# Projections c, h and b of a decoder layer computed as plain weight-stationary tiles among the row products of q, qm and gy

**Profiler page.** The page is one execution under the profiler, slowest core; times in us unless marked ns, Lnnn a source line. Parts: engine busy times, 40 slices in busy tenths (PEclk is TensorE's granted clock), DMA queues, the critical chain, the costliest instruction groups (busy, mean ns, idle before and its releaser), DMA issues.

```text
span 325.2 us, 5266 instructions; the slowest of 8 cores (317.5 to 325.2 us)
## 1 busy us (share of the span) xinstructions
PE 293.9 (90%) x1970; PEld 231.8 (71%) x1970; DVE 262.9 (81%) x475; ACT 193.0 (59%) x322; POOL 28.9 (9%) x38
## 2 busy tenths in 40 slices
PE   0459999899999989999999999889999999999944
PEld 0459995699848985355566755557999899999822
DVE  0555697986599999898987889994378999999984
ACT  0667896972385247476589687644255466667621
POOL 2001664060010110000000000000000000000001
PEclk9969999999999999999999999999699999999995
DMA  6999999880159923999598999999968999999401
GB/s 110 255 286 336 308 347 327 286 303 2 25 192 289 317 84 124 332 329 337 199 363 269 301 322 340 320 319 353 340 243 312 313 327 321 344 344 338 196 2 33
DMA packets 13273, 85.30 MB, mean 262 GB/s; under 512 B 1532, under 2 KB 1660, under 8 KB 3904
## 3 DMA queue, kind: packets, MB, share of 16 engines
q1 hardware_dynamic: 12760, 83.83, 78.0%
q0 software_dynamic: 272, 1.05, 1.0%
q10 hardware_dynamic: 216, 0.09, 0.2%
HBM read 84.70 MB, written 0.26 MB: 261 GB/s over the span
## 4 chain that ended last, share of the span: by engine, by line
PE 40%; DVE 38%; DMA 8%; issue 5%; ACT 4%; SPq 4%; ACTq 0%; DVEq 0%
DVE wlo L1040 20%; PE bank L1181 10%; PE bank L1183 9%; PE bank L1182 9%; DMA x<-x_rows 8%; DVE taps L1145 3%; DVE conv L1154 3%; PE bank L1415 2%; ACT whi L839 2%; PE bank L1221 2%; PE bank L1200 2%; DVE work L1082 2%; PE bank L1436 2%; DVE taps L1140 1%; PE bank L1228 1%
## 5 line engine op out<-in xcount | busy, mean ns | idle before, releaser
L1040 DVE TENSOR_TENSOR wlo<-raw,whi 128x1024 fp32r<-128x1024 f32 (+2 forms) x119 | 136.6, 1189 | 19.6 <-ACT whi L839 19.1
L839 ACT ACTIVATE whi<-raw 128x1024 fp32r<-128x1024 f32 (+2 forms) x120 | 116.4, 1022 | 8.6 <-DMA raw<-panel 5.0
L1228 PE MATMUL bank<-x_t,raw 128*128 128x66 f32 x352 | 55.2, 255 | 1.2 <-DVE x_t L967 0.6
L1228 PEld LDWEIGHTS bank<-x_t,raw 128*128 128x128 f32 x352 | 52.4, 194 | 1.7 <-issue 0.8
L1181 PE MATMUL bank<-whi,xn_hi 128*128 128x256 f32 x128 | 38.1, 297 | 16.0 <-DVE wlo L1031 12.4
L1181 PEld LDWEIGHTS bank<-whi,xn_hi 128*128 128x128 f32 x128 | 25.9, 202 | 16.5 <-issue 12.4
L1182 PE MATMUL bank<-whi,xn_lo 128*128 128x256 f32 x128 | 37.6, 293 | 0.0
L1183 PE MATMUL bank<-wlo,xn_hi 128*128 128x256 f32 x128 | 37.5, 293 | 0.0
L1181 PE MATMUL bank<-whi,xo_hi 128*68 128x512 f32 (+2 forms) x96 | 36.1, 380 | 0.0
L1182 PE MATMUL bank<-whi,xo_lo 128*68 128x512 f32 (+2 forms) x96 | 34.9, 367 | 0.0
L1183 PE MATMUL bank<-wlo,xo_hi 128*68 128x512 f32 (+2 forms) x96 | 34.9, 366 | 0.0
(11 more groups left out here) (210 smaller groups left out, 549.1 us busy)
## 6 DMA issues: line engine op xcount, KB each, us to landing
raw<-panel SPq DMA_DIRECT2D x71, 1024.0 KB, 9.9
raw<-panel SPq DMA_DIRECT2D x4, 512.0 KB, 13.0
x_tok<-x SPq DMA_DIRECT2D x4, 512.0 KB, 18.5
raw<-panel SPq DMA_DIRECT2D x2, 592.0 KB, 21.4
x_feat<-x_features SPq DMA_DIRECT2D x1, 1024.0 KB, 16.6
mem_feat<-mem_features SPq DMA_DIRECT2D x1, 1024.0 KB, 18.9
mem_tok<-mem POOLq DMA_DIRECT2D x1, 1024.0 KB, 11.1
x_feat<-x_features SPq DMA_DIRECT2D x2, 256.0 KB, 8.4
```

What stands on the lines that cost most here:

```text
L839: act.activation(whi[split_at[p] % N_SPLIT][:, sl], raw[place[p]][:, sl], ACT.Copy)\
L1040: dve.tensor_tensor(wlo[at][:, sl], raw[place[p]][:, sl], whi[at][:, sl], ALU.subtract)\
L1228: return pe.matmul(ps[:, c * UPR:(c + 1) * UPR], w[:, k, c * P:(c + 1) * P], x2_t[:, k, :], start=start, stop=stop)
```

**Starting point.**

- measured, median of 3: 324.46 us
- profiled execution, span of its slowest core (core 7): 325.2 us
- spans of the eight cores: 317.5 to 325.2 us
- busy: PE, PEld, DVE, ACT: 293.9, 231.8, 262.9, 193.0 us
- DMA: 85.30 MB, mean 262 GB/s
- PE and DVE busy, 60 to 80 us: 18.64 and 16.02 of 20
- 80 to 100 us: 20.00 and 16.43 of 20
- 100 to 120 us: 18.90 and 19.42 of 20
- 120 to 140 us: 20.00 and 17.90 of 20
- 140 to 160 us: 20.00 and 18.65 of 20
- 160 to 180 us: 20.00 and 16.83 of 20
- 200 to 220 us: 17.71 and 19.57 of 20

**Computes.**

```python
def hybrid_layer(x, mem, ...):
    xn = rmsnorm(x, g_mix)
    proj = xn @ w_in                     # 1024 x 6952 columns
    (b_a, c_a, h_a, q, k, v, qi, ki, wi, qm, gate_logits) = jnp.split(
        proj, np.cumsum(IN_SPLITS)[:-1].tolist(), axis=-1)

    y_a = (b_a * causal_dwconv(c_a * h_a, conv_a_w)) @ w_a_out
    ...
    y_b = dsa_attention(q, k, v, qi, ki, wi) @ w_b_out      # top 128 of 512 keys by the indexer
    ...
    y_m = (softmax(qm . km) @ vm) @ w_m_out                 # 256 memory tokens
    gates = jax.nn.sigmoid(gate_logits.astype(jnp.float32)).astype(x.dtype).reshape(B, T, N_BRANCH, D)
    merged = gates[:, :, 0] * y_a + gates[:, :, 1] * y_b + gates[:, :, 2] * y_m
    x = x + merged @ w_o
    up = causal_dwconv(rmsnorm(x, g_ffn) @ w_up, conv_f_w)
    gate, val = jnp.split(up, 2, axis=-1)
    return x + (jax.nn.silu(gate) * val) @ w_down
```

**Modification.** The panels of c, h and b become whole. Their 96 tiles of 128x128 weights are stationary, with the core's own 68 rows, scaled by their norm factors ahead of it, streaming past; one tile is set behind each of the 96 row products of q, qm and gy ("hosts", which are all split now, 12 products to a panel). The results come out with features on the partitions, so the turns of u and b and their evictions go. The order of panels is new: c, h, b and gy are loaded between k, v, km and vm. Attention units start at vm (0, 0) and not at the end of vm 1, and v 1 carries two top-k rounds to a block. Own factors, their product with the rows (`xo`), and the places and release times of the weight buffers are fitted to that. The order of wa, wy and wm panels changes a little.

```diff
+GUESTS = ("c", "h", "b")
+GUEST_PANELS = [(kind, i) for kind in GUESTS for i in range(2)]
+HOSTS = [("q", 0), ("q", 1), ("qm", 0), ("qm", 1), ("gy", 0), ("gy", 1), ("gy", 2), ("gy", 3)]
+HOSTED, TILES = 12, 16
+
 
 def whole(panel):
 
-    return panel[0] == "up" and panel[1] % 2 == 0 or panel in (("gy", 0), ("gy", 1), ("c", 0), ("c", 1))
+    return panel[0] == "up" and panel[1] % 2 == 0 or panel[0] in GUESTS
 
 
 def plan():
 
-    panels = [(kind, i) for kind in ("k", "qi", "q", "v", "qm", "gy", "km", "vm", "c", "h", "b") for i in range(2)]
-    panels += [("gy", 2), ("gy", 3)] + [(kind, i) for kind in ("ga", "gm") for i in range(4)]
-    panels += [(kind, i) for i in range(2) for kind in ("wa", "wy", "wm")] + [("wo", i) for i in range(4)]
+    panels = [("k", 0), ("k", 1), ("qi", 0), ("qi", 1), ("q", 0), ("c", 0), ("q", 1), ("c", 1), ("v", 0), ("qm", 0), ("h", 0),
+              ("qm", 1), ("v", 1), ("h", 1), ("gy", 0), ("b", 0), ("gy", 1), ("km", 0), ("km", 1), ("gy", 2), ("b", 1),
+              ("gy", 3), ("vm", 0), ("vm", 1)]
+    panels += [(kind, i) for kind in ("ga", "gm") for i in range(4)]
+    panels += [("wa", 0), ("wa", 1), ("wy", 0), ("wm", 0), ("wy", 1), ("wm", 1)] + [("wo", i) for i in range(4)]
     for j in range(FT // 2):
         panels += [("up", 2 * j), ("up", 2 * j + 1)] + [("down", j - LAG)] * (j >= LAG)
     panels += [("down", d) for d in range(FT // 2 - LAG, len(DOWN))]
 
-    at_unit = [("vm", 1), ("c", 0), ("c", 1), ("h", 0), ("h", 1), ("b", 0), ("b", 1), ("gy", 2), ("gy", 3), ("ga", 0)]
+    at_unit = [("vm", 0, 0), ("vm", 0, 1), ("vm", 1, 0), ("vm", 1, 1), ("ga", 0), ("ga", 1), ("ga", 2), ("ga", 3), ("gm", 0),
+               ("gm", 1)]
+    guests_read = {("qm", 0): "c", ("gy", 1): "h", ("gy", 3): "b"}
+    main = [p for p in panels if p[0] not in GUESTS]
...
+    def unit(at):
+        if at in at_unit:
+            u = at_unit.index(at)
+            add(("score", u))
+            later(1, ("exp", u))
+            later(2, ("normalise", u))
+            later(3, ("turn", ("p", u)))
+            later(4, ("av", u))
...
                 product("product", (kind, i, t // 2), t % 2)
-                for _ in range(2 if (kind, i) == ("v", 0) else 1):
+                unit((kind, i, t))
+                for _ in range(2 if kind == "v" else 1):
...
-        elif kind in ("q", "qm", "c", "h", "b"):
+        elif kind in ("q", "qm"):
             product("product", (kind,), i)
             if kind == "q" and i == 1:
                 add(indexer.pop(0))
             elif kind == "qm":
-                add(("features", 5 + 2 * i), ("features", 6 + 2 * i), rounds.pop(0))
-            if kind in ("q", "qm") and i == 1:
+                add(rounds.pop(0))
+            if i == 1:
                 chain((kind,))
-            if (kind, i) == ("h", 1):
-                later(1, ("turn", ("u",)))
-                later(2, ("short conv",))
-            if (kind, i) == ("b", 1):
-                later(1, ("turn", ("b",)), ("short conv low",))
         elif kind[0] == "g":
             product("product", (kind, i // 2), i % 2)
             if kind == "gy" and i < 2:
-                add(rounds.pop(0))
+                add(("features", 5 + 2 * i), ("features", 6 + 2 * i), rounds.pop(0))
         elif kind in ("wa", "wm", "wy"):
...
+        if (kind, i) in guests_read:
+            add(("guest read", guests_read[kind, i]))
+            if (kind, i) == ("gy", 1):
+                add(("short conv",))
+            if (kind, i) == ("gy", 3):
+                add(("short conv low",))
+        unit((kind, i))
...
+    place, free_at = [], [0] * N_RAW + [at[p] for p in (("gy", 0), ("gm", 0), ("gm", 2), ("wa", 0), ("wo", 1), ("ga", 0))]
     for n, p in enumerate(panels):
         place.append(free_at.index(min(free_at)))
-        free_at[place[n]] = at[p] + 1 if whole(p) else at[panels[max(n - 2, 0)]] + (n + 1) / 1000
+        if p[0] in GUESTS:
+            free_at[place[n]] = at[HOSTS[(TILES * GUEST_PANELS.index(p) + TILES - 1) // HOSTED]] + 1
+        else:
+            free_at[place[n]] = at[p] + 1 if whole(p) else at[main[max(main.index(p) - 2, 0)]] + (n + 1) / 1000
...
+        guest_bank = {"c": o_bank, "h": s_bank[1], "b": o_bank}
...
+                elif step == ("guest read", "c"):
+                    act.wait_ge(guest_ready, 2)
+                    act.activation(c_feat[:, :, :], four(guest_bank["c"][:, 0:4 * R], R), ACT.Copy).then_inc(c_read, 1)
...
+                elif kind == "own factors":
+                    n = turn_of[step]
+                    dve.wait_ge(turn_ready, n + 1)
+                    dve.tensor_tensor(xo[:, :, :], xo[:, :, :], t_bank[n % 2][:, 0:R].unsqueeze(1).to_broadcast([P, KD, R]),
+                                      ALU.mult).then_inc(turn_read["dve"], 1)
+                    wait_turn_read(dve, n)
+                    dve.sem_inc(xo_done, 1)
+                elif step == ("guest read", "h"):
+                    dve.wait_ge(guest_ready, 4)
+                    dve.wait_ge(c_read, 1)
+                    dve.tensor_tensor(ubuf[:, :, HALO:HALO + R], four(guest_bank["h"][:, 0:4 * R], R), c_feat[:, :, :],
+                                      ALU.mult).then_inc(h_read, 1)
+                elif step == ("guest read", "b"):
+                    dve.wait_ge(guest_ready, 6)
+                    dve.tensor_tensor(cv[:, 1, :], cv[:, 0, :], guest_bank["b"][:, 0:4 * R], ALU.mult).then_inc(b_read, 1)
...
+                    dve.wait_ge(h_read, 1)
+                    dve.tensor_copy(ubuf[:, :, 0:HALO], ubuf[:, :, HALO + OWN:HALO + R]).then_inc(u_done, 1)
...
-            def own_rows_whole(ps, p, part):
-
-                w = whole_panel(p)
-                pe.wait_ge(raw_landed[place[p]], 16 * filled[p])
+            def guest_tile(g):
+
+                n, c, k = g // TILES, g % TILES // KD, g % KD
+                of, half = GUEST_PANELS[n]
+                p = panel_at[of, half]
+                if g == 0:
+                    pe.wait_ge(xo_done, 1)
+                    wait_bank_read(pe, KEYS - 1)
+                if g == 2 * TILES:
+                    pe.wait_ge(s_read["act"], IH)
+                if g == 4 * TILES:
+                    pe.wait_ge(c_read, 1)
+                if g % TILES == 0:
+                    pe.wait_ge(raw_landed[place[p]], 16 * filled[p])
+                at = (2 * half + c) * R
+                tile = pe.matmul(guest_bank[of][:, at:at + R], whole_panel(p)[:, k, c * P:(c + 1) * P], xo[:, k, :],
+                                 start=k == 0, stop=k == KD - 1)
+                if g % TILES == TILES - 1:
+                    tile.then_inc(guest_ready, 1)
+
+            def own_rows_hosting(ps, a, p, part, host):
+
+                w = split_panel(p)
                 for k in range(4):
-                    last = pe.matmul(ps[0:R, :], xo[:, 4 * part + k, :], w[:, k, :], start=(part, k) == (0, 0),
-                                     stop=(part, k) == (1, 3))
+                    if k % 2 == 0:
+                        wait_piece(pe, p, k // 2)
+                    pe.matmul(ps[0:R, :], a[0][:, k, :], w[0][:, k, :], start=(part, k) == (0, 0), stop=False)
+                    guest_tile(HOSTED * host + 3 * k)
+                    pe.matmul(ps[0:R, :], a[1][:, k, :], w[0][:, k, :], start=False, stop=False)
+                    guest_tile(HOSTED * host + 3 * k + 1)
+                    last = pe.matmul(ps[0:R, :], a[0][:, k, :], w[1][:, k, :], start=False, stop=(part, k) == (1, 3))
+                    guest_tile(HOSTED * host + 3 * k + 2)
                 return last
...
+                elif kind in ("q", "qm", "ga", "gm", "gy"):
                     p = panel_at[kind, 2 * key[1] + part if len(key) > 1 else part]
                     x = [h[:, 4 * part:4 * part + 4, :] for h in (xo_hi, xo_lo)]
-                    if whole(panels[p]):
-                        pe.wait_ge(xo_done, 1)
-                        last = own_rows_whole(ps, p, part)
+                    if panels[p] in HOSTS:
+                        last = own_rows_hosting(ps, x, p, part, HOSTS.index(panels[p]))
                     else:
...
+                    if u == 1:
+                        pe.wait_ge(h_read, 1)
...
+                    if u == 0:
+                        pe.wait_ge(b_read, 1)
```

More of the change, by code:

```diff
@@ L107, in plan @@
         ("features", 3))
-    for p, (kind, i) in enumerate(panels):
+    for p, (kind, i) in enumerate(main):
         if kind == "k":
@@ L133, in plan @@
             add(("copy factors",))
-        if p + N_SPLIT - 1 < len(panels) and not whole(panels[p + N_SPLIT - 1]):
-            add(("split", p + N_SPLIT - 1), ("split low", p + N_SPLIT - 1))
+        if p + N_SPLIT - 1 < len(main) and not whole(main[p + N_SPLIT - 1]):
+            ahead = panels.index(main[p + N_SPLIT - 1])
+            add(("split", ahead), ("split low", ahead))
         if kind == "up" and i % 2 == 1 and i > 1:
@@ L151, in plan @@
                 later(1, ("key factors",))
```

(72 more changed lines are left out.)

17 lines of the change are left out of this document (removed).

**Forecast.** TensorE was taken as the bound where the change acts: 26.2 us removed, 5.6 (gy splits) and 15.4 (96 tiles) added, net 5.2 us less, lasting to the end. Forecast 319.3 us, range 313 to 325.

**Effect.** Run time went up by 5.7%.

The changed kernel takes 342.75 us, the median of 4 runs (341.46 to 344.82), beside 324.25 us for the kernel before: a ratio of 1.0569 with the interval 1.0507 to 1.0631, some 18.4 us slower.

A forecast was written before the change was run, and what follows sets the result against it.

The forecast's parts named there:

- "Spreading the own panels there uses" the idle transfers: Between 73 and 130 us transfers stood nearly idle in several slices; own panels loaded there would use that, no cost given.
- TensorE bounds the kernel where the change acts: From 125 to 192 us waits run through TensorE's matmuls; from 88 to 115 VectorE's chain, TensorE nearly as full; net 5.2 us less.
- the 4.7 forecast: Off TensorE, two split panels fewer were to save VectorE 4.7 us.
- "Packing top-k rounds and gy splits could make VectorE the bound": Ahead of 125 us, this packing could make VectorE the bound and bring the gain to zero; within 1% had chance 0.21.
- The sum on TensorE: Removed 26.2 us; added 5.6 for gy 0 and 1 splits and 15.4 for 96 tiles at 0.16; net 5.2 less.
- The strongest way to slower: Guest tiles' weight loads stay mostly bare, 0.3 us a tile, 29 us against 20.6 saved, about 333 us; slower overall 0.12.

**Why the prediction was wrong.**

The forecast was 319.3 us, 5 us faster; the kernel took 342.75, 18.4 slower. The main cause has two parts of like size, both ahead of vm, and neither is the amount of TensorE's work. First, the early weight buffers. With the panels of c, h and b (the guest panels, whose tiles ride among the row products) taken out of loads and buffers, the changed kernel stood at 1.0238 of the kernel before and not 1.0569, 10.7 us less. Second, VectorE's load ahead of vm. With every second top-k round left out, 11 us of VectorE's work, the changed kernel took 332.1 us, 9.8 less, while the same cut in the kernel before gave 1.3. Both together brought it to 325.5 us, level with the kernel before (ratio 1.0025). As the kernel before gains 1.3 us by the cut in rounds, some 2 us of the slowdown stay open.

- **"Spreading the own panels there uses" the idle transfers.** This step failed, and worst; its cost was put at nothing. The transfers stood idle in parts of 73 to 130 us because no memory was free, not because nothing was to be loaded: on core 0 of the kernel before the load queue waits there 34.8 us for two products on TensorE (by the kernel's text the last of v and one of vm 1), over whose operands the next buffer lies, and 16.9 us for VectorE's splits. Only four weight buffers exist until v is done. Guest panels hold theirs from landing until the last of 16 tiles (in the timeline of the load queue c 1 is issued at 38.0 us and its buffer passed on at 91.5), so split panels in need of a load stood one behind the other in one buffer: v 0 behind q 0, and later v 1, gy 0, gy 1. On the chain of waits of core 0 two such loads start when VectorE has finished the panel before, and take 12.4 us (v 0) and 5.8 us (gy 1). ScalarE, which has the split of gy 1 ahead of other work in its order, stands still, and VectorE behind it. ScalarE's waits for panels rose from 5.0 to 23.9 us; with the guests out of the list of buffers they were 4.6. Part of the price went through TensorE's clock: behind the first wait TensorE was nearly idle for 10 us on core 0, the granted clock fell to 0.50, and about 2.6 us were lost at it (in the kernel before it was 1.00 there on every core). That loss is inside the 10.7 us only in part: with the guests out of the list of buffers the clock from 55 to 60 us was still 0.57 to 1.00. Withholding two of the four buffers in the kernel before, with nothing else changed, cost 8.8 us with the same waits (24.7 us). The bytes cost little: leaving the six loads out with the buffers as they were gave 2.7 us, which is not clear of the noise. The Trainium skill, Perfetto Trace Analysis, "Tensor Engine Instruction (MATMUL, LD_WEIGHTS)", notes that ScalarE and VectorE are strict in order, while TensorE reorders to a small extent; the trace agrees, one late split (5.84 us for its load) held both up.

- **TensorE bounds the kernel where the change acts.** This is the second step that failed. It was right from 125 to 192 us: the stage between vm and wo became 27.1 us shorter on core 0, by the work that left it. Wrong for where that work went. The prediction saw that the chain from 88 to 115 us was VectorE's and set it aside, since TensorE was nearly as full. VectorE was at 19.4 of 20 us from 100 to 120 already. The change put four gy splits there (4 x 2.36 = 9.4 us; gy 0 and 1 had none before, gy 2 and 3 came behind vm), with the short convolution and the last top-k rounds, and took nothing away. That estimate of 9.4 us is close to the 9.8 that the cut in top-k rounds brought back, but the splits were not tried by themselves. Two split panels fewer in the whole kernel (4.5 us less busy, near the 4.7 forecast) did not help ahead of vm; the four splits that went, of h and b, stood behind it.

- **"Packing top-k rounds and gy splits could make VectorE the bound" and bring the gain to zero.** The mechanism was right, its size was not: it was priced at the 5 us of the gain and is about 10. Of these the packing of eight rounds into v 1 is some 4 us (339.0 us with four of them moved to km); that the rest is the amount is inferred.

- **The sum on TensorE.** A tile was taken as 0.16 us and measured 0.17 at full clock, so 96 are 16.3 us and not 15.4, and the net 4.3 and not 5.2. It was never seen as a gain: even with both costs taken away the kernel only drew level. One part of the rest was not priced: the first tile needs the rows scaled by their norm factors, and TensorE stood still for that from the first q product at 57.56 to the first tile at 61.54.

- **The strongest way to slower, bare weight loads at 0.3 us a tile.** Its 333 us were nearer to the result than the forecast, for a reason that did not hold. A tile costs 0.17 us though its two loads are listed at 0.22 us each, so they are largely hidden; and with 84 of 96 tiles left out the kernel took 341.5 us, no less by its ratio (at a lower granted clock, 0.72 to 0.83 with few tiles against 0.83 to 1.00 with all, from 100 to 140 us on cores 2 to 7). The Trainium skill, TensorE: Matmul & The Clock Gate, "Step-by-step: what each phase is for", has the next tile's weights loaded while the present matmul runs; the trace agrees, with 0.17 us for a tile against 0.44 for its two loads.

Open is how much the 10.7 us of the buffers would be with all 85 MB still loaded. With the guest loads left out in both runs, the list of buffers alone made 8.1 us, and withholding two buffers in the kernel before made 8.8; each has an interval of some 3 to 4 us either way. How the two costs divide among single panels and splits stays open too.

**What to carry to other kernels.**

Before loads are moved into a stretch where transfers stand idle, ask why they stand idle: follow each buffer from issue to release, and count for each panel how far ahead of its use its buffer comes free. A panel that is consumed slowly costs its buffer for that whole time, whatever it saves on the engine. And where the chain of waits runs over one engine while another is "nearly as full", work moved there has to be summed for both.

**What the runs showed of the hardware.**

An interleaved 128x128 float32 tile behind a product of 512 columns costs 0.17 us, hardly less than the 0.175 behind products of 256 columns in the kernel before (two tiles and three products of 0.117 in 0.70 us): the wider neighbour hid little more of its weight load.

The granted clock fell where TensorE stood still: in the changed kernel TensorE was busy 1.29 and 1.09 of 5 us in two stretches of core 0, the clock was 0.85 and 0.50 in them, and 0.50 in the next one (full clock is 2.4 GHz, the lower level 1.2). A product and a tile together then took 0.755 us, and 0.405 at full clock.

It was also lower in the run in which TensorE had less to do. With 84 tiles left out it was 0.83 and 0.74 in two stretches of 20 us of core 4 in which the matmuls were busy 13.4 and 14.5 us; with all tiles it was 0.91 in both. Core 4 of the run with few tiles, and of the changed kernel, 100 to 140 us:

```profile
100.00:120.00 20.00, 13.40 (x76) 10.21 (x75) 18.36 (x34) 11.90 (x18) 1.22 (x2) 0.83 0.52 190
120.00:140.00 20.00, 14.45 (x91) 14.04 (x90) 19.45 (x36) 7.02 (x11) 0.93 (x1) 0.74 0.56 192
...
100.00:120.00 20.00, 17.43 (x129) 16.24 (x129) 19.35 (x35) 10.79 (x17) 1.21 (x2) 0.91 0.48 175
120.00:140.00 20.00, 16.25 (x119) 15.64 (x119) 19.45 (x36) 7.84 (x14) 1.22 (x2) 0.91 0.61 211
```

An experiment that takes TensorE's work away can therefore give back less than that work's time; that it did so here was not separated from VectorE's being the bound.
